# Order of the first loads, of the first matmuls and of the heads' spread in a two-layer mLSTM and MoE trunk

## The diff under test

The eight small row loads (biases, convolution weights, norm weights) go from SyncE's queue to the front of ScalarE's. The load of x is split by columns: the lower 512 columns are issued between the first two units, the upper 512 ahead of the modulation unit ("ada", 0, 1). The first projection unit comes in two loads of 1 MB with a semaphore of its own for the first. On TensorE the transposes of x are split too: the lower half right after the first `ada_unit`, the upper half inside the first projection; `small_columns` goes ahead of the second `ada_unit`; the zero matmuls change from 10, 3, 4 and 2 to 6, 2, 3 and 6. `running_sums` writes each head's row to 32 partitions, the running maximum and its negation are taken on 128 partitions, and `spread_rows` selects with matrices of 32 rows in two row groups, partitions 0 to 31 and 32 to 63, two heads each, into two banks in turn. The 4x512 constant for the selection is replaced by a 64x128 one, of which one part is filled after the constants are signalled. The hunks left out renumber semaphores.

```diff
--- before.py
+++ after.py
@@ -116,10 +116,10 @@
         ones = sb("ones", [P, P])
         partials = sb("partials", [P, P])
         fold = sb("fold", [P, G + EXPERTS])
-        pick_i = sb("pick_i", [8, HEADS])
+        pick_i = sb("pick_i", [8, HEADS, 32])
         pick_f = sb("pick_f", [8, HEADS])
-        pick_negf = sb("pick_negf", [8, HEADS])
-        head_row = sb("head_row", [HEADS, HEADS, P])
+        pick_negf = sb("pick_negf", [8, HEADS, 32])
+        third_row = sb("third_row", [64, P])
         slots = sb("slots", [P, CAP])
         zeros = sb("zeros", [P, COLS], BF16)
         parked = sb("parked", [P, G])
@@ -154,7 +154,7 @@
         mixT = sb("mixT", [P, KC, SEQ])
 
         gate_pre, gate_neg, gate_ln = mixT[0:8, 0, :], mixT[0:8, 1, :], mixT[0:8, 2, :]
-        a_row, neg_g, neg_m = mixT[0:HEADS, 3, :], mixT[0:HEADS, 4, :], mixT[0:HEADS, 5, :]
+        a_row, neg_g, neg_m = mixT[0:HEADS, 3, :], mixT[:, 4, :], mixT[0:HEADS, 5, :]
         hb = sb("hb", [P, T, WM])
         expo = sb("expo", [P, HEADS, 3 * P])
 
@@ -164,7 +164,7 @@
         b_moe_rows = hb[0:8, :, :]
         ln2_rows = expo[0:2 * KC, 3, 0:P]
         cums = [sb(f"cums{i}", [8, P + SEQ]) for i in range(2)]
-        maxs = [sb(f"maxs{i}", [HEADS, P + SEQ]) for i in range(2)]
+        maxs = [sb(f"maxs{i}", [P, P + SEQ]) for i in range(2)]
         a_col = sb("a_col", [P, T, HEADS])
         exp_neg_m = sb("exp_neg_m", [P, T, HEADS])
         den = sb("den", [P, T, HEADS])
...
@@ -413,33 +413,34 @@
             eng.dma_start(b_gates_col[:, l:l + 1], b_gates[l].rearrange("(k a) -> k a", a=1)).then_inc(small_landed[l], 16)
             eng.dma_start(w_gates_sb[:, l, :, :], w_in[l].rearrange("(k p) n -> p k n", p=P)[:, :, COL_GATES:COL_GATES + 8]).then_inc(small_landed[l], 16)
 
+        def load_x(eng, half, signal):
+
+            cols = slice(half * COLS, (half + 1) * COLS)
+            for t in range(T):
+                eng.dma_start(X[:, t, cols], x[0, t * P:(t + 1) * P, cols]).then_inc(signal, 16)
+
         block = ctx.enter_context(nc.Block())
 
 
         @block.sync
         def _(sp):
             sp.dma_start(c_rows, c.rearrange("a (k p) -> (a k) p", p=P)).then_inc(c_landed, 16)
-            for n in range(2):
-                sp.dma_start(ring[n][:, :, :], unit_source(UNIT_AT[n])).then_inc(landed[n], 16)
-            sp.dma_start(b_ada_rows, b_ada.rearrange("l (k p) -> k l p", p=P)).then_inc(cols_landed, 16)
-            sp.dma_start(w_conv_rows[0:3 * CH, :, :], w_conv.rearrange("l k (c p) -> (k c) l p", p=P)).then_inc(cols_landed, 16)
-            sp.dma_start(w_conv_rows[3 * CH:3 * CH + HEADS, :, :], mh_norm_w.rearrange("l (h p) -> h l p", p=P)).then_inc(cols_landed, 16)
-            sp.dma_start(b_moe_rows[0:4, :, :], b_ada[:, 3 * D:5 * D].rearrange("l (r n) -> r l n", n=COLS)).then_inc(cols_landed, 16)
-            sp.dma_start(b_moe_rows[4:6, :, :], ln1_g.rearrange("l (r n) -> r l n", n=COLS)).then_inc(cols_landed, 16)
-            sp.dma_start(b_moe_rows[6:8, :, :], ln1_b.rearrange("l (r n) -> r l n", n=COLS)).then_inc(cols_landed, 16)
-            sp.dma_start(ln2_rows[0:KC, :], ln2_g[0].rearrange("(k p) -> k p", p=P)).then_inc(cols_landed, 16)
-            sp.dma_start(ln2_rows[KC:2 * KC, :], ln2_b[0].rearrange("(k p) -> k p", p=P)).then_inc(cols_landed, 16)
+            sp.dma_start(ring[0][:, :, :], unit_source(UNIT_AT[0])).then_inc(landed[0], 16)
+            load_x(sp, 0, x_landed)
+            sp.dma_start(ring[1][:, :, :], unit_source(UNIT_AT[1])).then_inc(landed[1], 16)
             for l in range(DEPTH):
                 for unit in STREAM[l]:
                     n = PLACE[unit]
                     if n < 2:
                         continue
-                    if unit == ("proj", 0, 0):
-                        for t in range(T):
-                            sp.dma_start(X[:, t, :], x[0, t * P:(t + 1) * P, :]).then_inc((x_landed, x_late)[t], 16)
+                    if unit == ("ada", 0, 1):
+                        load_x(sp, 1, x_late)
                     if BEFORE[n] is not None:
                         released(sp, BEFORE[n])
                     to, what = unit_place(unit), unit_source(unit)
+                    if unit == ("proj", 0, 0):
+                        sp.dma_start(to[:, :, 0:COLS], what[:, :, 0:COLS]).then_inc(first_query, 16)
+                        to, what = to[:, :, COLS:2 * COLS], what[:, :, COLS:2 * COLS]
                     if unit == ("ada", 0, 3):
                         sp.dma_start(to[:, 0:4, :], what[:, 0:4, :]).then_inc(first_rows, 16)
                         to, what = to[:, 4:KC, :], what[:, 4:KC, :]
@@ -518,10 +519,10 @@
             pool.memset(all_ones[:, :], 1.0)
             pool.memset(lower[:, :, :], 1.0)
             pool.memset(ones[:, :], 1.0).then_inc(const_step, 1)
-            pool.memset(pick_i[:, :], 0.0).then_inc(const_step, 1)
+            pool.memset(pick_i[:, :, :], 0.0).then_inc(const_step, 1)
             pool.memset(pick_f[:, :], 0.0).then_inc(const_step, 1)
-            pool.memset(pick_negf[:, :], 0.0).then_inc(const_step, 1)
-            pool.memset(head_row[:, :, :], 0.0).then_inc(const_step, 1)
+            pool.memset(pick_negf[:, :, :], 0.0).then_inc(const_step, 1)
+            pool.memset(third_row[:, :], 0.0).then_inc(const_step, 1)
             pool.wait_ge(const_step, 9)
             select(ident[:, :], [[-1, P]], 0, 1, ALU.not_equal, 1.0).then_inc(const_step, 1)
             for r in range(4):
@@ -532,10 +533,10 @@
             select(causal[:, 0:SEQ], [[1, SEQ]], 0, -1, ALU.is_ge, MASKED).then_inc(const_step, 1)
             select(causal[:, SEQ:SEQ + P], [[1, P]], 0, -1, ALU.is_ge, MASKED).then_inc(const_step, 1)
             select(before[:, :], [[1, P]], 0, -1, ALU.is_gt, 0.0).then_inc(const_step, 1)
-            select(pick_i[:, :], [[-1, HEADS]], 0, 1, ALU.not_equal, 1.0).then_inc(const_step, 1)
+            select(pick_i[:, :, :], [[-1, HEADS], [-1, 32]], 0, 1, ALU.not_equal, 1.0).then_inc(const_step, 1)
             select(pick_f[:, :], [[-1, HEADS]], -HEADS, 1, ALU.not_equal, 1.0).then_inc(const_step, 1)
-            select(pick_negf[:, :], [[-1, HEADS]], -HEADS, 1, ALU.not_equal, -1.0).then_inc(const_step, 1)
-            select(head_row[:, :, :], [[-1, HEADS], [0, P]], 0, 1, ALU.not_equal, 1.0).then_inc(const_step, 1)
+            select(pick_negf[:, :, :], [[-1, HEADS], [-1, 32]], -HEADS, 1, ALU.not_equal, -1.0).then_inc(const_step, 1)
+            select(third_row[:, :], [[0, P]], -2, 1, ALU.not_equal, 1.0).then_inc(const_step, 1)
             select(lower[:, :, :], [[1, G], [-1, G]], 0, 0, ALU.is_gt, 0.0)
             pool.iota(slots[:, :], pattern=[[1, CAP]], base=1, channel_multiplier=0,
                       allow_small_or_imprecise_dtypes=True).then_inc(const_step, 1)
@@ -543,15 +544,16 @@
                       allow_small_or_imprecise_dtypes=True).then_inc(const_step, 1)
             pool.wait_ge(const_step, 23)
             pool.memset(tmp[:, 0:1], 0.0).then_inc(consts, 1)
+            select(third_row[:, :], [[0, P]], -34, 1, ALU.not_equal, 1.0).then_inc(const_step, 1)
             pool.memset(fold[:, :], 0.0).then_inc(const_step, 1)
             for r in range(4):
-                pool.wait_ge(const_step, 24 + r)
+                pool.wait_ge(const_step, 25 + r)
                 select(fold[:, :], [[-1, G + EXPERTS]], -32 * r, 1, ALU.not_equal, 1.0).then_inc(const_step, 1)
 
             for l in range(DEPTH):
                 if l:
                     pool.wait_ge(x_full, l)
-                    pool.memset(v_ext[:, :, :, DK:DK + 1], 1.0).then_inc(ones_back, 1)
+                    pool.memset(v_ext[:, :, :, DK:DK + 1], 1.0).then_inc(rows_spread, 1)
                     load_route(l)
                 norm_rows(l, 0)
                 if l == 0:
@@ -633,11 +635,10 @@
                 pe.wait_ge(ada_part, j + 1)
                 columns((6, 0)[j // 2], HEAD[j], partials, part[:, j % 2, :], in_ext)
 
-            def transpose_x():
-
-                pe.wait_ge(x_landed, 16)
-                pe.wait_ge(x_late, 16)
-                for kc in range(KC):
+            def transpose_x(half):
+
+                pe.wait_ge((x_landed, x_late)[half], 16 * T)
+                for kc in range(4 * half, 4 * half + 4):
                     for t in range(T):
                         o = kc % 2 * SEQ + t * P
                         last = pe.transpose(bank[kc // 2][:, o:o + P], X[:, t, kc * P:(kc + 1) * P], ident[:, :])
@@ -647,17 +648,17 @@
             def head():
 
                 ada_unit(0)
+                transpose_x(0)
+                head_columns(0)
+                small_columns()
+                stay_busy(2, 3)
+                ada_unit(1)
                 stay_busy(3, 3)
-                head_columns(0)
-                stay_busy(4, 3)
-                ada_unit(1)
-                small_columns()
                 head_columns(1)
-                transpose_x()
-                stay_busy(2, 4)
```

(49 more changed lines are left out.)

## The computation

```python
cond = jax.nn.silu(c)                                   # c (1, 1024)
for l in range(2):
    mod = cond @ w_ada[l] + b_ada[l]                    # 6 x 1024
    sh1, sc1, gt1, sh2, sc2, gt2 = jnp.split(mod, 6, axis=-1)
    u = x * (1 + sc1) + sh1                             # x (256, 1024)
    proj = u @ w_in[l]                                  # q, k, v, o, gates i and f, conv parts
    ...
    # stabilised mLSTM, 4 heads: running sum of log-sigmoid(f), running maximum m of (i - sum),
    # probabilities exp(i_s - sum_s - m_t) under a causal mask, times q k^T, times v
    ...
    mix = jnp.concatenate([h, y_conv], axis=-1) @ w_out[l]
    x = layer_norm(ALPHA * x + (1 + gt1) * mix, ln1_g[l], ln1_b[l])
    u = x * (1 + sc2) + sh2
    y = hier_moe(u, ...)                                # 16 experts, 2 of a group of 4 per token
    x = layer_norm(ALPHA * x + (1 + gt2) * y, ln2_g[l], ln2_b[l])
```

## Where the time went without the edit

| | before |
| --- | --- |
| time, median of 3 | 807.36 us |
| profiled execution: time, span | 807.2 us, 805.4 us |
| PE busy | 778.6 us (97%) |
| DVE busy | 393.2 us (49%) |
| ACT busy | 99.1 us (12%) |
| POOL busy | 72.5 us (9%) |
| read from HBM | 290.84 MB, 362 GB/s over the span |
| chain that ended last | PE 85%, DMA 6%, DVE 4%, issue 3% |

### One profiled run, no edit

How to read it: one execution, slowest core, us unless ns; L and a number is a source line. 1 busy time by engine, 2 the same in 40 slices (tenths; PEclk the granted TensorE clock), 3 DMA queues, 4 the chain that set the end, 5 groups by cost and what they waited for, 6 DMA issues and landing times.

```text
span 805.4 us, 9179 instructions
## 1 busy us (share of the span) xinstructions
PE 778.6 (97%) x3778; PEld 419.8 (52%) x3798; DVE 393.2 (49%) x820; ACT 99.1 (12%) x213; POOL 72.5 (9%) x94
## 2 busy tenths in 40 slices
PE   7999999999999999999999999999999999999994
PEld 2775588565434434443348558855534443443431
DVE  0138999885432341333158469738642333234135
ACT  2021201022101101110121120101201110110110
POOL 4000151401000000000004103030010000000000
PEclk9999999999999999999999999999999999999998
DMA  9995999999999999999996587975699999999991
GB/s 315 397 409 197 391 370 362 409 415 374 403 414 411 414 414 410 415 412 412 415 409 253 209 325 280 374 287 236 257 386 413 412 415 411 413 416 411 414 395 57
DMA packets 71029, 292.54 MB, mean 363 GB/s; under 512 B 4496, under 2 KB 4776, under 8 KB 62792
## 3 DMA queue, kind: packets, MB, share of 16 engines
q1 hardware_dynamic: 68712, 291.62, 91.6%
q0 software_dynamic: 1216, 0.25, 0.2%
q10 hardware_dynamic: 1056, 0.03, 0.1%
HBM read 290.84 MB, written 1.05 MB: 362 GB/s over the span
## 4 chain that ended last, share of the span: by engine, by line
PE 85%; DMA 6%; DVE 4%; issue 3%; ACT 1%; POOL 1%; DVEq 0%; POOLq 0%
PE bank L806 23%; PE bank L701 14%; PE bank L830 12%; PE bank L793 8%; PE bank L718 7%; DMA ring<-in_w_up_dram 6%; PE bank L969 5%; PE bank L852 4%; PE bank L732 3%; PE bank L578 1%; PE bank L592 1%; PE bank L814 1%; PE bank L860 1%; DVE X L1363 1%; DVE tmp L1362 1%
## 5 line engine op out<-in xcount | busy, mean ns | idle before, releaser
L701 PE MATMUL bank<-uT,ring 128*128 128x256 f32 x512 | 113.8, 382 | 0.0
L701 PEld LDWEIGHTS bank<-uT,ring 128*128 128x128 f32 x512 | 96.6, 190 | 17.7 <-issue 5.0
L806 PE MATMUL bank<-ring,uT 128*64 128x512 f32 x448 | 99.2, 593 | 2.0 <-DMA ring<-in_w_up_dram 2.0
L830 PE MATMUL bank<-ring,hb 128*64 128x512 f32 x448 | 99.6, 595 | 1.4 <-ACT hb L1109 1.4
L806 PE MATMUL bank<-ring,qT 128*64 128x512 f32 x448 | 99.4, 594 | 0.0
L1252 DVE SCALAR_TENSOR_TENSOR bench<-ring,cond,bench 128x1024 f32<-128x1024 f32 x63 | 86.1, 1367 | 2.9 <-DMA ring<-in_w_ada_dram 0.8
L1475 DVE SCALAR_TENSOR_TENSOR kT<-bank,share,v_flat 128x512 f32<-128x512 f32 x32 | 24.0, 749 | 92.3 <-PE bank L830 92.3
L793 PEld LDWEIGHTS bank<-ccT,X 128*128 128x128 f32 x512 | 61.5, 197 | 10.8 <-issue 10.8
L806 PEld LDWEIGHTS bank<-ring,uT 128*64 128x64 f32 x448 | 31.6, 137 | 64.7 <-issue 60.0
L793 PE MATMUL bank<-ccT,X 128*128 128x128 f32 x512 | 64.3, 284 | 0.1
L830 PEld LDWEIGHTS bank<-ring,hb 128*64 128x64 f32 x448 | 30.9, 137 | 62.8 <-issue 60.5
(11 more groups left out here) (285 smaller groups left out, 718.2 us busy)
## 6 DMA issues: line engine op xcount, KB each, us to landing
ring<-in_w_gate_dram SPq DMA_DIRECT2D x28, 2048.0 KB, 18.9
ring<-in_w_up_dram SPq DMA_DIRECT2D x28, 2048.0 KB, 19.4
ring<-in_w_down_dram SPq DMA_DIRECT2D x28, 2048.0 KB, 16.9
ring<-in_w_ada_dram SPq DMA_DIRECT2D x23, 2048.0 KB, 14.1
ring<-in_w_in_dram SPq DMA_DIRECT2D x14, 2048.0 KB, 15.5
ring<-in_w_out_dram SPq DMA_DIRECT2D x4, 2048.0 KB, 13.0
bench<-in_w_gate_dram SPq DMA_DIRECT2D x4, 2048.0 KB, 13.8
bench<-in_w_up_dram SPq DMA_DIRECT2D x4, 2048.0 KB, 18.1
```

Source lines behind the costliest of these rows:

```text
L701: last = pe.matmul(bank[4 + i // 2][:, i % 2 * SEQ:(i % 2 + 1) * SEQ], w[:, j, col:col + P], uT[:, 4 * k + j, :], start=(k == 0 and j == 0 ...
L806: last = pe.matmul(bank[bk][CAP * j:CAP * (j + 1), :], xg[b][:, 4 * h + k, CAP * j:CAP * (j + 1)], ring[s[h]][:, 4 * j + k, :], start=(h = ...
L830: last = pe.matmul(bank[6 + half][CAP * j:CAP * (j + 1), :], hhT[:, f, CAP * j:CAP * (j + 1)], ring[s[h]][:, 4 * j + 2 * i + half, :], sta ...
```

## Measured

Run time stayed within half a per cent, down by 0.27%.

The changed kernel takes 806.04 us, the median of 20 executions (803.89 to 807.90), beside 808.24 us (806.20 to 810.28) of 20 executions of the kernel before. The ratio is 0.9973 with a 95% interval of 0.9964 to 0.9983, so 2.2 us less, 1.4 to 2.9 us by the interval. The profiled execution has a span of 802.5 us, 2.9 us under that of before.

The account below looks back on a forecast made before the run. The prediction took TensorE to bound the kernel. From 807.36 us it subtracted 1.3 us for the start and 1.8 us for the spread, about 804.3 us; allowing for a part that fails it predicted 804.6 us, range 803.0 to 807.0.

Parts of the forecast that it names:

- first step: Whole kernel: TensorE bounds it, loads wait for slots TensorE frees, so time won early in either layer reaches the end.
- second step: Heads' spread in each layer: two row groups run at once, saving about 0.9 us per layer, 1.8 us in all.
- the wider running maximum costs nothing: Running maximum in each layer: taken on more partitions, it has as many columns as before and adds no time.
- the spread's term: Heads' spread, both layers: 1.8 us less in all, from 1.97 us for eight instructions of 256 columns before.
- 1.3 us less for the start: Start of the kernel: fewer zero matmuls, spread transposes of x and smaller constants, net of half-clock losses, save 1.3 us.
- the zero matmuls at half clock ahead of the first unit: Start, TensorE: six instead of ten save about 1.6 us; the first unit, partly at half clock, gives back about 0.6 us.
- the transposes: Start, 2.74 us at half clock: half fills time before the second unit, half comes inside the projection.
- GpSimd's smaller constants: Start of the kernel: the smaller constants give some 0.3 us.
- the half clock may move onto the second modulation unit: Start, TensorE: the dip may well move ahead onto this unit; no separate cost given in the 1.3 us estimate.
- The way to slower that the prediction feared most: Bias rows' 3.81 us issue is their own: ScalarE 1.7 us later, second unit 1 us more, no row-group overlap; about 809 us.

## Afterwards

### Why the kernel became faster, and where the prediction was right and wrong

The kernel takes 806.04 us where the kernel before takes 808.24 us, ratio 0.9973 (0.9964 to 0.9983). The main cause is the spread of the heads' maximum: with it alone changed the kernel took 805.40 us, ratio 0.9967 (0.9953 to 0.9980), and with the start alone changed 808.94 us, ratio 1.0006 (0.9994 to 1.0018).

Only a part of that gain is a shorter path. In the traces the spread saves TensorE 1.3 us in both layers together and the start costs it 0.3 us, so the path is 1.0 us shorter. The other 1.2 us aren't in any step of the change; a fall of TensorE's clock behind the old spread is the likely cause, as told below, and its share isn't measured.

The prediction's first step was that TensorE bounds the kernel and that time won early reaches the end. It held as far as the traces tell: all that was won by 71 us, 0.4 us, is still there at 380 us, and the loads stand nearly still at 70 to 80 us after as before.

The second step, that two row groups work at once and save 0.9 us in each layer, held: the stretch went from 2.16 to 1.30 us. It is the second group that does it: four matmuls in one group took 1.97 us with 32 rows and 1.99 us with 128. The Trainium skill (TensorE: Matmul & The Clock Gate, section "Why this matters for your kernels") says that matmuls on different row groups run concurrently and that one of 32 rows takes as long as one of 128; these traces agree with both.

The step "the wider running maximum costs nothing" was nearly true of VectorE, whose eight doubling steps take 3.64 us instead of 3.54 us, and left out TensorE: the sums that write 128 rows instead of 4 take 1.58 us and not 1.38 us. With that the spread's term is 1.3 us and not 1.8 us.

The step "1.3 us less for the start" failed. The trace shows 0.26 us more, and with the start alone changed the kernel measured 0.5 us more by the ratio, within its uncertainty. What the prediction listed as won was won: 1.3 us on the zero matmuls at half clock ahead of the first unit and 0.7 us on the transposes; of the 0.3 us for GpSimd's smaller constants, 0.13 us came (the first zero matmul starts at 8.01 us and not at 8.14 us). Three things ate it. It said that the half clock may move onto the second modulation unit, but its sum leaves no room for it: that unit's matmuls took 3.57 us instead of 1.92 us. It missed that half a megabyte of x and the small rows now land ahead of this unit's load, which landed at 17.5 us and not at 15.8 us and cost a wait of 0.82 us. And it counted the transposes moved into the projection as won, though the projection has to wait for the second unit's columns, which VectorE and ScalarE turn into u: before, the transposes filled that time (from 21.09 to 23.97 us); now six zero matmuls fill it from 22.73 us on, TensorE still waits 0.21 us for ScalarE, and the upper transposes come on top, 0.9 us inside the projection.

Loading the unit ahead of x took the wait away and left the unit slow in the one trace taken (3.30 us) and the time the same (805.17 us, ratio 0.9972), so the wait alone wasn't the brake. Where the half clock falls is chance in part: with the same start and only the order of the heads changed, one trace had the second unit at full clock (1.92 us) and the projection at 23.04 us, 1.4 us earlier. Over twelve executions of the start alone no gain was left.

The way to slower that the prediction feared most, that the 3.81 us issue belongs to the bias rows themselves, didn't come: at the head of ScalarE's queue the issue took 0.41 us, and ScalarE's activation of the condition wasn't late.

The prediction lacked one mechanism, which came to the help of its sum. Behind the spread of 4-row matmuls TensorE's clock fell to 1.2 GHz, the lower of its two levels, in some executions, for about 3.4 us, and the projection matmuls there took 8.83 us instead of 7.13 us; it was seen in both layers of the kernel with the start alone changed. With the 4-row spread issued twice this showed in both layers and the kernel took 814.03 us; with a spread of 128 rows issued twice, equally long, it didn't and the kernel took 810.34 us. Over ten traces it stood behind a 4-row spread in four of six places and behind one of 32 or 128 rows in none of fourteen.

The trace of the kernel before shows no such fall, so what it cost this kernel on average can only be estimated. Four kernels with a spread of 32 or 128 rows, 8 to 20 executions each, were all faster than the length of their path says: by 1.2 us with the whole change, by 1.4 us with the spread alone, by 1.1 us with 32 rows in one group (0.2 us faster on a path 0.9 us longer) and by 1.8 us with 128 rows in one group (0.9 us faster on the same longer path). Each of these is uncertain by about 1 us. The kernel that kept the 4-row spread, the start alone, was 0.5 us slower on a path 0.4 us longer, so nothing is left over there. The 4-row spread issued twice gives another estimate: 3.5 us of longer stretches and two falls of 1.7 us would make 6.9 us, and it came 6.1 us over the kernel before, which leaves 0.8 us, uncertain by over 1 us too, that the kernel before already paid. So the estimates go from 0.8 to 1.8 us, a fall of 1.7 us once in one or two executions.

The mean granted clock of an execution doesn't settle it. One such stretch lowers the mean by 0.5 x 3.4 / 805 = 0.002, and of 61 executions of the kernel before that were timed beside the experiments 20 were under 0.992; but so were 3 of the 20 of the whole change and 6 of the 10 with the spread of 128 rows issued twice. Other things move the mean as much: the half clock behind the last matmul, 5.2 to 8.5 us long in the ten traces; the half clock at the start, which the record holds in three of the traces and not in the other seven, though six zero matmuls took the same 2.74 us with and without it; and a stretch of 3.4 us near 206 us, far from the spread, in two traces.

So 1.0 us of path and about 1.2 us beyond it make the 2.2 us measured. The waits for the experts' loads, 2.0 us in the trace of before and none in that of after, were 1.0 us with the spread alone changed and 2.0 us with the 32-row spread in one group; whether the change has a share in them stays open. The range held the time. The forecast of 804.6 us was 1.4 us too low, of which 0.9 us is its starting point: the three runs of the kernel before had a median of 807.36 us, twenty have 808.24 us. Its gain of 2.8 us was near the 2.2 us measured, but by luck, through errors of opposite sign: 1.6 us too much for the start and 0.5 us too much for the spread on the one side, and 1.2 us that wasn't thought of on the other.

### What to carry to other kernels

A small matmul that can't be left out is cheaper as several in different row groups (1.30 us instead of 2.16 us here). Where the operands have few rows, replicating them over more partitions cost VectorE 0.1 us and TensorE's sums 0.2 us, and no half clock was seen behind the spread any more. Moving work at a start that is padded with zero matmuls moves the half clock with it; before counting such a gain, look at what will run where the clock falls next, and price it at half speed. Work taken off TensorE ahead of a wait for another engine isn't won: look at what releases the next stage. Where single executions scatter by 4 to 5 us, one pair of traces doesn't tell a gain of 2 us, nor does the mean granted clock; many executions of kernels with one part of the change each do.

### What the runs showed of the hardware that was not expected

- A stretch of 4-row matmuls (3.69 us, with four small transposes ahead) was followed by half clock in both layers; one of 128-row matmuls of which all but one row of the selecting matrix are zero (3.72 us) was not.
- Half clock also came far from the spread: near 206 us, behind two short waits of TensorE (0.83 and 0.69 us) with small transposes between them, in two of the ten traces (the second unit's load ahead of x, and the spread of 128 rows issued twice). Sixteen matmul instructions took 5.35 us there in the second of these, where sixteen of the same kind take 3.60 us at full clock. The kernel before has the same two waits without it.
- The clock of the same start differs between executions. In three traces with the same instructions ahead of it, the first unit (10.68 us) took 1.98, 2.87 and 3.30 us, as the full clock came at 10.9, 12.6 and 13.7 us. The Trainium skill (TensorE: Matmul & The Clock Gate, section "What's actually happening") says that the number of matmuls at half clock varies from run to run of one kernel, and the traces agree.
- In the order 0, 2, 1, 3 of heads the record has the matmul of head 1, third in the program and in the other row group, start with that of head 0 at 68.42 us, ahead of head 2 at 68.93 us. The same page of the Trainium skill (section "Step-by-step: what each phase is for") says that matmuls stay in program order; across row groups this record, as it names them, differs.
- The issue of the bias rows took 3.81 us on SyncE's queue behind two loads of 2 MB and 0.41 us at the head of ScalarE's: the time belonged to the queue and not to the load. In the timelines of ScalarE's and SyncE's queues in the kernel after:

```profile
0.80 0.41 ACTq L1118 DMA_DIRECT2D expo<-in_b_ada_dram  x1
...
3.48 4.24 SPq L442 DMA_DIRECT2D ring<-in_w_in_dram  x1
```

SyncE's first projection load, behind the two units and the lower half of x, now takes 4.24 us to issue in its turn.
